# Linear queries' weights inside the first stage's chunks, and the items behind them one place up

## What was changed

The weights of the linear queries travel inside the chunks (a chunk's row grows from 784 to 1040 floats), and are rounded, split and multiplied chunk by chunk, behind the linear keys. The item `gq` is gone, and every later item lands one place earlier in the order; `mq` and `sq` alone are loaded in halves. The memory queries accumulate in bank 5 of the second group rather than in the bank of the stick-breaking values. The memory keys and values are rounded and split in two halves, and TensorE waits for each half by itself. ScalarE takes the linear queries right behind the linear keys, and rounds `sq` ahead of the softplus.

```diff
--- before.py
+++ after.py
@@ -36,7 +36,8 @@
 SQ, SK, SV, SG, MQ, MG = 1552, 1808, 2064, 2320, 2576, 2832
 VA = HW + RANK
 VKA = VA + HW
-XW = OWN + VKA
+VKQ = VKA + HW
+XW = OWN + VKQ
 
 SIGMOID_SET, EXP_LN_SET = 2, 6
 LEVELS = [64, 32, 16, 8, 4, 2, 1]
@@ -45,7 +46,7 @@
 TO_END, FROM_START = NL, NL + 1
 
 
-D_COLS = {"mq": MQ, "gk": GK, "gq": GQ, "sq": SQ}
+D_COLS = {"mq": MQ, "sq": SQ}
 GATE_COLS = [GG, GG + 2 * P, SG, MG]
 X_OWN = 2
 GATED_AT = 5
@@ -80,15 +81,15 @@
     CHUNKS = [(k, k + 1) for k in range(KC)]
     NC = len(CHUNKS)
     UNITS = ["sv", "gk", "gq", "mq", "sq", "km", "vm", "sk", "gv0"]
-    ITEMS = ["gq", "mq", "sq", "mem", "km", "vm", "wk", "gv0", "next"]
-    IN_HALVES = {"gq": 1, "mq": 3, "sq": 5}
+    ITEMS = ["mq", "sq", "mem", "km", "vm", "wk", "gv0", "next"]
+    IN_HALVES = {"mq": 1, "sq": 3}
 
     ACT_TAKES = ["sv", "gk", "gq", "mq", "sq", "km", "vm", "sk", "gv0"]
     DVE_TAKES = ["sv", "mq", "sq", "km", "sk"]
     PLAIN = 2
     LAID = NL + 1 - PLAIN
 
-    LANDS = {"gq": (2, None), "mq": (0, "chunk 1"), "sq": (1, "chunk 3"), "mem": (2, "gq"), "km": (0, "mq"), "vm": (1, "sq"),
+    LANDS = {"mq": (2, None), "sq": (0, "chunk 1"), "mem": (1, "chunk 3"), "km": (0, "sq"), "vm": (1, "mem"),
              "wk": (0, "km"), "gv0": (1, "vm"), "next": (0, "wk")}
 
     READER = {"mem": "gq", "km": "mq", "vm": "sq", "gv0": "km", "next": "vm"}
@@ -128,10 +129,10 @@
         v_ps, kt_ps, bank = all_banks[:, 0, :], all_banks[:, 1, :], all_banks[:, 2:8, :]
         va_ps = all_banks[:, 0:2, 0:VA]
         ga_ps = bank[0:RANK, 4, 0:OWN]
-        acc_of = {"gk": bank[:, 1, :], "gq": bank[:, 2, :], "mq": v_ps, "sq": kt_ps, "km": bank[:, 3, :], "vm": kt_ps,
+        acc_of = {"gk": bank[:, 1, :], "gq": bank[:, 2, :], "mq": bank[:, 5, :], "sq": kt_ps, "km": bank[:, 3, :], "vm": kt_ps,
                   "sk": v_ps, "gv0": kt_ps}
 
-        BEFORE = {"mq": "sv", "sq": "sv", "vm": "sq", "sk": "mq", "gv0": "vm"}
+        BEFORE = {"sq": "sv", "vm": "sq", "sk": "sv", "gv0": "vm"}
         logit_ps, kq_ps = bank[:, 0, :], bank[:, 0, :]
         kd_ps = bank[:, 1, 0:W]
         mo_ps = bank[:, 1, 0:HW], late_ps
@@ -163,11 +164,11 @@
 
         def split_at(c):
 
-            return 2 * c + 4
+            return 3 * c + 5
 
         def pieces(name):
 
-            n = 2 if name in IN_HALVES or name == "next" else 1
+            n = 2 if name in IN_HALVES or name in ("km", "vm", "next") else 1
             return [slice(i * 2 * D // n, (i + 1) * 2 * D // n) for i in range(n)]
 
         def pieces_before(name):
@@ -207,7 +208,11 @@
             return chunk_raw(c)[:, :, 0:OWN], *(x[:, X_OWN, slice(*CHUNKS[c])] for x in xs)
 
         def wv_chunk(c, *xs):
-            return chunk_raw(c)[:, :, OWN:XW], *(x[:, slice(*CHUNKS[c]), :] for x in xs)
+            return chunk_raw(c)[:, :, OWN:OWN + VKA], *(x[:, slice(*CHUNKS[c]), :] for x in xs)
+
+        def gq_chunk(c, *xs):
+            return (chunk_raw(c)[:, 0, OWN + VKA:XW].rearrange("p (a c) -> p a c", a=2),
+                    *(x.rearrange("p (a k c) -> p a k c", a=2, c=P)[:, :, c, :] for x in xs))
 
         def of_unit(name):
             return acc_of[name].rearrange("p (a t) -> p a t", a=2)
@@ -397,26 +402,29 @@
             nc.scalar.activation(hi[:, :, 0:VA], raw[:, :, 0:VA], ACT.Copy).then_inc(chunk_rounded, 1)
             act.wait_ge(keys0_loaded, 16)
             nc.scalar.activation(hi[:, :, VA:VKA], raw[:, :, VA:VKA], ACT.Copy).then_inc(chunk_rounded, 1)
+            raw, hi = gq_chunk(0, words("gq")[0])
+            nc.scalar.activation(hi, raw, ACT.Copy).then_inc(chunk_rounded, 1)
             for c in range(1, NC):
                 act.wait_ge(chunk_loaded[c], 16)
                 raw, hi = x_chunk(c, x_hi)
                 nc.scalar.activation(hi, raw, ACT.Copy).then_inc(chunk_rounded, 1)
                 raw, hi = wv_chunk(c, wvka[0])
                 nc.scalar.activation(hi, raw, ACT.Copy).then_inc(chunk_rounded, 1)
-            round_item("gq")
+                raw, hi = gq_chunk(c, words("gq")[0])
+                nc.scalar.activation(hi, raw, ACT.Copy).then_inc(chunk_rounded, 1)
+            round_item("mq")
             take_decays()
             take("sv")
             turned_decays()
             take("gk")
-            round_item("mq")
+            take("gq")
+            round_item("sq")
             softplus()
-            round_item("sq")
-            take("gq")
             round_item("mem")
             take_g(0)
             take_g(1)
+            take("mq")
             round_item("km")
-            take("mq")
             take("sq")
             round_item("vm")
             factors(0)
@@ -544,16 +552,22 @@
             for n, cols in enumerate((slice(0, VA), slice(VA, VKA))):
                 dve.wait_ge(chunk_rounded, n + 1)
                 nc.vector.tensor_tensor(lo[:, :, cols], raw[:, :, cols], hi[:, :, cols].bitcast(F32), ALU.subtract).then_inc(chunk_split, 1)
+            dve.wait_ge(chunk_rounded, 3)
+            raw, hi, lo = gq_chunk(0, *words("gq"))
+            nc.vector.tensor_tensor(lo, raw, hi.bitcast(F32), ALU.subtract).then_inc(chunk_split, 1)
             for c in range(1, NC):
-                dve.wait_ge(chunk_rounded, 2 * c + 1)
+                dve.wait_ge(chunk_rounded, 3 * c + 1)
                 raw, hi, lo = x_chunk(c, x_hi, x_lo)
                 nc.vector.tensor_tensor(lo, raw, hi.bitcast(F32), ALU.subtract).then_inc(chunk_split, 1)
-                dve.wait_ge(chunk_rounded, 2 * c + 2)
+                dve.wait_ge(chunk_rounded, 3 * c + 2)
                 raw, hi, lo = wv_chunk(c, *wvka)
                 nc.vector.tensor_tensor(lo, raw, hi.bitcast(F32), ALU.subtract).then_inc(chunk_split, 1)
-            split_item("gq")
+                dve.wait_ge(chunk_rounded, 3 * c + 3)
+                raw, hi, lo = gq_chunk(c, *words("gq"))
+                nc.vector.tensor_tensor(lo, raw, hi.bitcast(F32), ALU.subtract).then_inc(chunk_split, 1)
+            split_item("mq")
             take("sv")
-            split_item("mq")
+            split_item("sq")
             dve.wait_ge(log_done, 1)
             nc.vector.scalar_tensor_tensor(soft, logit_ps.rearrange("p (a t) -> p a t", a=PAIRS), 0.0, soft, ALU.min, ALU.subtract
                                            ).then_inc(la_done, 1)
@@ -563,12 +577,11 @@
                     cols = slice(s * P, (s + 1) * P)
                     nc.vector.tensor_tensor_scan(gsum[:, a, cols], unit[:, :], soft[:, a, cols], 0.0, ALU.mult, ALU.add
                                                  ).then_inc(summed, 1)
-            split_item("sq")
             split_item("mem")
             references(0, 0, 4)
+            take("mq")
             split_item("km")
             references(0, 4)
-            take("mq")
             take("sq")
             split_item("vm")
             multiply(0)
@@ -593,29 +606,29 @@
         @block.tensor
         def _(pe):
             def stream(c):
-                pe.wait_ge(chunk_split, split_at(c) - (1 if c else 2))
-                pe.wait_ge(chunk_rounded, 2 * c + 2 if c else 1)
-                for k in range(*CHUNKS[c]):
-                    xs = (x_hi[:, X_OWN, k, :], x_lo[:, X_OWN, k, :])
-                    for i in range(2):
-                        for n, (w, x) in enumerate(three_passes(*(w[:, k, 0:VA] for w in wvka), *xs)):
-                            if k == CHUNKS[c][0] and i == 0 and n == 2:
-                                pe.wait_ge(chunk_split, split_at(c) - (0 if c else 1))
-                            last = nc.tensor.matmul(va_ps[:, i, :], x[:, i * P:(i + 1) * P], w, start=(k == 0 and n == 0),
-                                                    stop=(k == KC - 1 and n == 2))
-                    if k == KC - 1:
-                        last.then_inc(ready, 1)
+                pe.wait_ge(chunk_split, split_at(c) - (2 if c else 3))
+                pe.wait_ge(chunk_rounded, 3 * c + 2 if c else 1)
+                xs = (x_hi[:, X_OWN, c, :], x_lo[:, X_OWN, c, :])
+                for i in range(2):
+                    for n, (w, x) in enumerate(three_passes(*(w[:, c, 0:VA] for w in wvka), *xs)):
+                        if i == 0 and n == 2:
+                            pe.wait_ge(chunk_split, split_at(c) - (1 if c else 2))
+                        last = nc.tensor.matmul(va_ps[:, i, :], x[:, i * P:(i + 1) * P], w, start=(c == 0 and n == 0),
+                                                stop=(c == KC - 1 and n == 2))
+                if c == KC - 1:
+                    last.then_inc(ready, 1)
+                for name, words_ in (("gk", [[w[:, c, VA + a * P:VA + (a + 1) * P] for w in wvka] for a in range(2)]),
+                                     ("gq", [[w[:, (a * KC + c) * P:(a * KC + c + 1) * P] for w in words("gq")] for a in range(2)])):
+                    if name == "gq" or c == 0:
+                        pe.wait_ge(chunk_rounded, 3 * c + 3 if name == "gq" else 2)
                     for a in range(2):
```

(34 more changed lines are left out.)

## What the kernel has to compute

```python
proj = x @ w_in                                        # (2048, 1024) @ (1024, 3088)
gq, gk, gv, gg, ga, sq, sk, sv, sg, mq, mg = _split_cols(proj)
log_a = jax.nn.log_sigmoid((ga @ w_a2 + b_a).astype(jnp.float32)) / GLA_GATE_NORM
o_gla = _gla(gq, gk, gv, log_a)                        # linear attention, 4 heads of 64/128, gated decay
o_sb = _stick_breaking(sq, sk, sv)                     # 4 heads of 64, strictly causal
kv = mem @ w_mkv                                       # memory: 256 tokens
o_mem = _mem_attn(mq, mem, w_mkv)                      # softmax attention into the memory
y = concat(o_gla * silu(gg), o_sb * silu(sg), o_mem * silu(mg)) @ w_out
x = _layer_norm(ALPHA * x + y, ln_g, ln_b)
```

## The kernel as it stood

| | |
|---|---|
| time, median of 3 runs | 363.98 us (363.77 lowest) |
| profiled execution | 362.8 us, span of its slowest core 361.0 us |
| spans of the cores | 360.0 to 361.0 us, granted TensorE clock 0.993 to 0.997 |
| busy | PE 349.4 us (97%), DVE 277.0 us (77%), ACT 211.0 us (58%), POOL 64.0 us (18%) |
| chain that ended last | PE 85%, ACT 4%, DMA 4%, DVE 3% |
| 0 to 8.5 us | PE busy 6.39 us, 190 GB/s |
| 8.5 to 20.5 us | PE busy 10.93 us, 317 GB/s, DMA share 0.99 |
| 20.5 to 61 us | PE busy 40.41 us, DVE 36.98 us, ACT 33.62 us, 181 GB/s |
| 61 to 100 us | PE busy 39.00 us, DVE 29.52 us |
| 100 to 361 us | PE busy 252.68 us, DVE 199.44 us |

### Its profile

One profiled execution on the slowest core, in us unless ns is written; L12 is line 12 of the kernel. 1 busy time (PEld: TensorE's weight loads), 2 busy tenths in 40 slices (PEclk: granted clock), 3 DMA queues, 4 the chain that ended last, 5 costly groups with the idle time before them and its releaser, 6 DMA issues.

```text
span 361.0 us, 7012 instructions; the slowest of 8 cores (360.0 to 361.0 us)
## 1 busy us (share of the span) xinstructions
PE 349.4 (97%) x2783; PEld 340.2 (94%) x2783; DVE 277.0 (77%) x505; ACT 211.0 (58%) x408; POOL 64.0 (18%) x82
## 2 busy tenths in 40 slices
PE   7989999999999999999999999999999999999991
PEld 6989999999999999999999999988999899999881
DVE  3759999685888767777697765999988787797556
ACT  3577789774555444464544546444589899691322
POOL 8601000021000000000011002726622423100002
PEclk9999999999999999999999999999999999999997
DMA  7987334331030210301203003333489788830003
GB/s 200 305 309 243 121 119 123 111 91 51 1 118 1 63 55 2 118 0 30 89 2 119 0 7 112 118 118 92 143 245 303 251 251 259 215 118 0 2 0 116
DMA packets 7819, 41.70 MB, mean 116 GB/s; under 512 B 873, under 2 KB 1418, under 8 KB 3820
## 3 DMA queue, kind: packets, MB, share of 16 engines
q1 hardware_dynamic: 7356, 40.74, 36.0%
q10 hardware_dynamic: 432, 0.52, 0.4%
HBM read 40.21 MB, written 1.05 MB: 114 GB/s over the span
## 4 chain that ended last, share of the span: by engine, by line
PE 85%; ACT 4%; DMA 4%; DVE 3%; POOL 1%; issue 1%; SPq 0%; DVEq 0%; ACTq 0%; POOLq 0%
PE bank L1771 40%; PE bank L648 11%; PE bank L1892 8%; PE bank L1958 6%; PE bank L1819 4%; PE bank L1808 4%; DMA gate<-in_w_own 2%; PE bank L1785 2%; PE bank L1786 2%; PE bank L712 2%; DMA x_raw<-in_first 2%; PE bank L1916 1%; PE bank L676 1%; PE bank L1876 1%; PE bank L1935 1%
## 5 line engine op out<-in xcount | busy, mean ns | idle before, releaser
L1771 PE MATMUL bank<-wvka_hi,x_hi 128*128 128x272 f32 (+1 forms) x224 | 65.2, 291 | 0.0
L1771 PE MATMUL bank<-wvka_hi,x_lo 128*128 128x272 f32 (+1 forms) x224 | 64.0, 286 | 0.0
L1771 PE MATMUL bank<-wvka_lo,x_hi 128*128 128x272 f32 (+1 forms) x224 | 63.8, 285 | 0.0
L1141 ACT ACTIVATE keep<-bank 128x512 f32<-128x512 f32 x28 | 16.7, 598 | 50.3 <-PE bank L1786 50.3
L1430 DVE TENSOR_TENSOR_SCAN prod<-keep,carry 128x256 f32<-128x256 f32 x56 | 44.1, 828 | 0.0
L1446 DVE TENSOR_TENSOR wT_lo<-bank,wT_hi 128x512 fp32r<-128x512 f32 (+1 forms) x32 | 21.5, 673 | 27.7 <-ACT wT_hi L1172 27.4
L1771 PEld LDWEIGHTS bank<-wvka_hi,x_lo 128*128 128x128 f32 x224 | 42.3, 189 | 0.0
L1771 PEld LDWEIGHTS bank<-wvka_hi,x_hi 128*128 128x128 f32 x224 | 42.3, 189 | 0.0
L1771 PEld LDWEIGHTS bank<-wvka_lo,x_hi 128*128 128x128 f32 x224 | 42.3, 189 | 0.0
L1172 ACT ACTIVATE wT_hi<-bank 128x512 fp32r<-128x512 f32 (+1 forms) x32 | 18.7, 584 | 35.6 <-PE bank L1808 35.5
L1892 PE MATMUL bank<-kd_hi,x_hi 128*128 128x256 f32 x112 | 31.8, 284 | 1.0 <-DVE kd_lo L1517 1.0
(11 more groups left out here) (339 smaller groups left out, 1082.2 us busy)
## 6 DMA issues: line engine op xcount, KB each, us to landing
x_raw<-in_xT SPq DMA_DIRECT2D x7, 1024.0 KB, 5.2
x_raw<-in_x_pre SPq DMA_DIRECT2D x5, 1024.0 KB, 5.5
x_raw<-in_w_gate SPq DMA_DIRECT2D x4, 1024.0 KB, 5.3
wo_raw<-in_w_out SPq DMA_DIRECT2D x4, 1024.0 KB, 9.2
x_raw<-in_w_gv SPq DMA_DIRECT2D x3, 1024.0 KB, 5.6
x_raw<-in_w_own SPq DMA_DIRECT2D x4, 512.0 KB, 9.9
x_raw<-in_w_mem SPq DMA_DIRECT2D x2, 1024.0 KB, 6.6
x_own<-in_x_pre SPq DMA_DIRECT2D x2, 1024.0 KB, 6.3
```

Of the source, the lines that this page charges most:

```text
L1141: last = nc.scalar.activation(buf[:, s], z, ACT.Sigmoid, scale=scale)
L1771: last = nc.tensor.matmul(out, a, b, start=start, stop=stop)
```

## Timing with the edit

The edit cost 1.0% of the run time.

| | before | changed |
|---|---|---|
| time, median | 363.64 us | 366.83 us |
| ratio to before | | 1.010, 95% interval 1.008 to 1.012 |
| profiled execution | 362.8 us | 367.86 us |
| span of the slowest core (core 2 in both) | 361.0 us | 365.9 us |
| mean span of the eight cores | 360.6 us | 364.2 us |

What follows compares the result with a forecast made beforehand. TensorE was taken as the bound from 20.5 us on. A head gain of 1.3 us, outweighed by a wait of about 3 us at the memory keys and a little more later, made 1.6 us more: 365.6 us, range 362.7 to 367.6 us.

Steps and rivals of the forecast that it cites:

- The memory keys wait about 3 us for VectorE.: At the memory keys: TensorE wants them near 37.4 us, VectorE's chain is ready near 40.3 us, a wait of about 3 us.
- The head of the kernel, up to the end of the linear keys and queries, gains about 1.3 us.: In the head: the larger chunks end near 24.9 us, where linear keys and queries ended near 26.2 us; gain about 1.3 us.
- The keys therefore start 1.3 us later.: At the memory keys: after the wait for VectorE, TensorE starts them 1.3 us later than in the kernel before.
- A little more may be lost at the stick-breaking keys.: Behind the memory keys: a little more may be lost where the stick-breaking keys wait for VectorE; no separate size given.
- Little later work takes it back.: Behind these waits: little later work has room to take the loss back, so 1.6 us more was expected.
- The strongest counter-case: At the memory keys: halves and reordering keep them ready in time, the head's gain stays, 362.6 us; no chance of its own.

## Afterwards

### Why the prediction was right, and which of its terms were off

The outcome: the time rises from 363.6 to 366.8 us, ratio 1.010 (1.008 to 1.012). The prediction named 365.6 us, in 362.7 to 367.6 us, and a small loss; direction and range held, the sum was short by half (1.6 us of loss against 3.2), because two of its terms came out too favourable, both to the same side.

The main cause is the one that it named: VectorE's work up to the memory keys does not move forward with TensorE's. The chain that leads to them (decay inputs, logits, softplus, scans, then VectorE's splits, which make the low words that TensorE multiplies) can start only when the eight chunks have ended, because the decay inputs are accumulated chunk by chunk as these loads land. The change puts 42 of the linear queries' 48 matmuls ahead of that end, where they delay the chain, and takes them away from behind it, where they covered it. On average over the cores the first product behind the chunks moves from 19.99 to 25.48 us, the copy of the turned decay inputs from 22.13 to 27.33 us, and the start of the stick-breaking keys from 53.63 to 57.42 us; the mean span rises by nearly the same, 360.6 to 364.2 us. Of these 3.8 us VectorE's chain makes 3.1: its low words for these keys are done at 56.70 in place of 53.58 us, and VectorE works without a stop of over 0.7 us from the scans to there. The proof is the kernel that keeps everything of the change but multiplies the linear queries behind the chunks (with the decay inputs copied ahead of the memory queries' rounding): 364.7 us, ratio 1.0025 (0.9987 to 1.0064), stick-breaking keys at 55.41 us, mean span 362.3 us. Its longest time, 365.2 us, lies under the shortest of the changed kernel, 366.2 us. So of 3.6 us of mean span about 1.9 are the products' place, with the order on ScalarE that belongs to it. The other 1.7 are there with the products behind the chunks again, and they arise in the chunks, which still end at 22.16 us in place of 19.99 us; TensorE waits for nothing longer than 0.3 us from there to the stick-breaking keys. That it is the chunks' size, and not the rounding and splitting of what was added to them, no run separates.

Point by point:

- *The memory keys wait about 3 us for VectorE.* Right: 2.78 or 2.79 us on all eight cores. The scans start 6.08 us later on the slowest core (33.93 against 27.85 us) and end 9.0 us behind the chunks, as estimated, and from there to the keys' split VectorE works without a break. Some luck is in the size: the chunks end 0.6 us later than estimated (25.5 against 24.9 us on average) and the keys' low words come later by as much (41.0 against 40.3 us), which leaves their difference alone.
- *The head of the kernel, up to the end of the linear keys and queries, gains about 1.3 us.* Too much. The place where the keys would have started without their wait moves from 38.61 to 38.2 us on average (40.99 less 2.79), a gain of 0.4 us, and from 39.03 to 39.02 us, nothing, on the slowest core. The larger second chunk lets TensorE start later (9.7 against 9.0 us on average, 10.94 us on the slowest core) and the memory queries begin at 25.5 us, not at 24.9 us. And the gain was counted against one core, whose linear queries began at 20.59 us behind a wait of 0.94 us; the mean of the eight is 19.99 us, and no other core had that wait.
- *The keys therefore start 1.3 us later.* They start 2.4 us later on average, 2.8 us on the slowest core, by the head's missing gain.
- *A little more may be lost at the stick-breaking keys.* Right in place, undersized: 1.4 us on average between the keys' start and the stick-breaking keys (16.4 against 15.0 us). Two things stand there side by side. After the gap the granted clock is 0.50 for about 3 us on five cores and about 6 us on two, which the prediction had no term for. And VectorE splits the stick-breaking keys' weights late: the one core that kept its clock waits 0.7 us for them. With the gap filled by 12 products of ones, matmuls whose result nobody reads, no core loses its clock, and the stick-breaking keys start half a microsecond earlier on average (56.92 against 57.42 us), yet the time stays (366.9 us, ratio 1.0097, against 366.8 us and 1.010), since all cores then wait 0.7 to 1.0 us for VectorE. So the clock is for the most part a symptom here, and VectorE's chain the limit.
- *Little later work takes it back.* Right: the span less the start of the stick-breaking keys is 306.7 to 307.0 us in the kernel before, the changed one and all eight variants, as a mean over the cores.

The strongest counter-case, that the halves and the new order keep the keys ready, fell with the 2.79 us. Neither order nor rounding alone cures it. With the stick-breaking queries rounded ahead of the turned decays the wait is 1.97 us and the time 365.9 us, since the softplus then waits 0.96 us for TensorE's logits; with the keys split ahead of VectorE's differences as well, the keys do not wait at all, but the memory values wait 2.05 us and the time is 365.7 us. What stays open is how much of the 1.9 us is TensorE's order and how much ScalarE's, which had to move with it. ScalarE's share should be small, an estimate from the changed kernel's rows: ScalarE stands idle for 1.6 to 2.4 us in front of the copy of the turned decay inputs on every core, so an earlier place for what stands before it gains nothing, and the copy of the linear queries, which went behind the softplus, takes about 0.5 us.

Open too is whether VectorE's idle time ahead of the scans, 2.6 to 4.0 us by core, could be used with the products in front. The kernel that tried it rounded the memory too early for its landing, TensorE waited up to 4.0 us for ScalarE, and the times were 366.9 and 367.5 us. But less that wait its stick-breaking keys start 28.4 to 28.5 us behind the chunks on six cores, against 31.2 us on the core of the changed kernel that kept its clock. If the memory landed in time, that alone would put them near 54.1 us, 0.5 us behind the kernel before; this is an estimate that no run shows.

### What to carry to other kernels

Work that hides a chain on other engines hides it only behind the point where the chain can start; moving such work ahead of that point costs twice, once in delay and once in cover. Before moving a unit forward to fill an idle wait, list what ran under it, and time that chain from its first input to its last consumer: here a gain of 0.4 us ahead of the memory keys bought a wait of 2.8 us in front of them. Read a wait on all cores before counting on it: the 0.94 us that the change set out to save stood on one core of eight. If closing a gap only moves it to the next consumer (keys, then values, then the next keys), the engine in the middle has no time left there, and the order of its work behind that point is not the lever; when its work can start, and what fits into its idle time before, may be.

### What the runs showed of the hardware

- A gap of 2.79 us on TensorE was followed by a granted clock of 0.50, 1.2 GHz, for about 3 us on five cores and about 6 us on two, and not on the eighth; a gap of 1.97 us (stick-breaking queries rounded early) by one of about 3 us on four of eight. All cores ran the same program. The Trainium skill's page "TensorE: Matmul & The Clock Gate", Part 1, says that the throttled clock is the default state and that activity releases it; the traces agree, as products of ones in the same gap kept the clock at 1.00 on all eight cores.
- A float32 product of ones of 128x128 appears as two matmuls about 0.12 us apart: 12 of them filled 2.84 us and 24 filled 5.52 us.
- The same load lands at quite different times on different cores of one execution: the rounding of the memory keys' weights, released by their landing, began at 36.25 us on one core of the changed kernel and at 39.12 us on another. Their place had come free at 31.45 and 32.81 us, so the load took 4.8 us on the one and 6.3 us on the other. A wait that one core shows need not exist on the next, so the marks were averaged over all eight.
